# First-layer attention on eight cores: high probabilities times both value halves in one 128-column matmul

## The chip, the cores and the metric

The kernel runs on the 8 cores of one Trainium2 chip. Each core has its own engines: TensorE (PE: matmuls, with the weight loads PEld beside them), VectorE (DVE), ScalarE (ACT), GpSimd (POOL), and SyncE (SP), which only starts transfers. The metric is the device time of the slowest core, in microseconds; lower is better.

## The reference, cut to what matters

One step of a two-layer encoder trunk runs over a prompt of 1024 tokens and 64 new tokens of a running stream. Each layer mixes sparse attention and retention. The part that the change touches is the attention: for each of 8 query heads, logits over the admitted keys that an indexer selected, a softmax, and the product with the values (2 value heads, each shared by 4 query heads, 64 wide), which is then multiplied by silu of a gate:

```python
logits = jnp.einsum('bqgrd,bqkgd->bqgrk', qg, k_g).astype(jnp.float32) * ATTN_SCALE
logits = jnp.where(sel_ok[:, :, None, None, :], logits, NEG_INF)
probs = jax.nn.softmax(logits, axis=-1).astype(v_all.dtype)
out = jnp.einsum('bqgrk,bqkgd->bqgrd', probs, v_g)
...
mixed = jnp.concatenate([attn * jax.nn.silu(a_gate), ret * jax.nn.silu(r_gate)], axis=-1)
```

## The kernel before

**Who does what.** The prompt is cut into tiles of 128 tokens. Six cores have a role. Core 0 runs the first layer on all eight prompt tiles and the second layer for the last tile; the others run the first layer on fewer tiles and the second on theirs (core 1: seven tiles). Core 2 runs the 64 new tokens over 2048 old keys. Cores 3 and 7 do nothing. A layer is several stages; the change lies in the last stage of the first layer of the prompt cores, which the code marks `deferred = layer == 0 and not sampled`.

**Precision.** Matmul operands are pairs of f16 numbers, a high part and the remainder. A product `P V` is made of three f16 matmuls that add up in PSUM: high P times high V, high P times low V, low P times high V.

**The stage.** The tiles come in the order 0, 7, 6, 5, 4, 3, 2, 1; a tile t has t + 1 blocks of 128 keys. For each tile and each of 8 heads (`g` numbers tile and head) the work goes:

- `QK`: TensorE multiplies queries and keys into one PSUM buffer for up to 1024 logits (line 3136); VectorE's `maxima` (lines 3023, 3031) scales, adds the mask, writes the logits to SBUF, takes the row maximum and frees the buffer.
- `EXP`: ScalarE takes exponentials and their sum (line 2942).
- `P`: TensorE transposes up to four key blocks at once into one of three PSUM banks (line 3147); ScalarE writes the high half (line 2979), VectorE the remainder (line 3100).
- `V`: TensorE's `values` multiplies the group with the values (line 3163), three matmuls of 64 columns for each block of 128 keys.
- `MIX`: after the eighth head VectorE's `mixed` inverts the eight sums (line 3037), multiplies the tile's 512 output columns by them out of PSUM (line 3053) and then by the gate (line 3058). The result goes on into the output projection (`MT`, `out0`, `out1`, line 381), which is done a piece at a time between the heads of the next tile, and so are `T0`, `T1` (line 3192, taken by ScalarE at line 394 and VectorE at line 400), `pp0`, `pp1` (line 3198), `NORM` (line 3078) and `PIN` (line 3110). VectorE takes `out0` and `out1` at line 3072.

**The order.** One list `order` is written out ahead of all engines; every engine runs its own part of it in this order. The transposes run two groups ahead of the value products, the query-key products three heads ahead of their use. `SEL` entries are seven steps (`SELECT`) of the next tile's key selection on VectorE (lines 1180 to 1194), placed in the middle of the tiles with more than 256 keys. `W` entries are pieces of weights that are converted to f16. In one turn m of the loop that builds the list, the entries come in this order: what was made in the turn before (`TAKE`), `P` of group m + 2 (with the next `QK` behind the last group of a head), `V` of group m, `SEL`, `W`, `EXP`, `MIX`, and the pieces between the heads. A tile of more than four blocks has two groups a head, a shorter one has one.

**Buffers.** The outputs of a tile gather in one PSUM bank; two banks (`OB`) take turns by tile. SyncE loads queries and gates of tile i + 2 when tile i is mixed.

The functions that the change touches, and what calls them:

Of the kernel before, what the change touches and what calls it, by code (L numbers as in the profile page):

```python
# [33 lines left out]
P = 128  # L34
# [78 lines left out]
def build(nc, I, O):  # L113

    role = nc.values_load(I["role"][0:1, 0:1], min_val=0, max_val=CORES - 1,
                          skip_runtime_bounds_check_because="the host gives each core its number")
    with ExitStack() as shared:
        sems = []

        def sem(name):  # L120
            s = shared.enter_context(nc.semaphore(name))
            sems.append(s)
            return s

        PS = shared.enter_context(nc.psum_tensor("PS", [P, 8 * 512], mybir.dt.float32))

        common = [*(f"filled{i}" for i in range(8)), *(f"freed{i}" for i in range(8)), *(f"s_stage{i}" for i in range(4)), "whi", "wlo"]
        names = [["h_in0", "h_in1", "h_in2", "ss", "rs", "hn", "vki", "kn", "ksq", "krs", "pchain", "vhi", "khi", "twice",
                  "hhi", "gains", "gth", "gp", "kept", "s_stage4", "wlo_pool", "wscaled"],
                 ["qhi", "scored", "ready", "both", "state", "state_in", "mss", "mrs", "rot", "m1", "sq", "th",  # L130
                  "tally", "bound", "rebase", "pass", "sel", "hhi"],
                 ["sq", "th", "qss", "qrs", "ready", "both", "part_hi", "part_lo", "tally", "bound", "pass", "sc", "sel", "p_in",
                  "h_in0", "h_in1", "top", "max", "prob", "used", "phi", "rden", "mix", "nss", "nrs", "nhn",
                  "gp", "gth", "hhi", "s_stage4", "wlo_pool", "wscaled"]]
        lasting = {name: sem(name) for name in ("s_const", "s_tables", "s_bias0", "state_out", *(f"kout{j}" for j in range(3)),
                                                *(f"{x}{j}" for x in ("q_out", "g_out", "q_in", "g_in", "y_out") for j in range(2)))}
        sets = [{name: sem(f"{which}_{name}") for name in common + own_names} for which, own_names in zip("abc", names)]
        q_spill = nc.dram_tensor("q_spill", (TILES, P, 8 * P), mybir.dt.float16, kind="Internal").ap()
        g_spill = nc.dram_tensor("g_spill", (TILES, P, ATTN), mybir.dt.float32, kind="Internal").ap()
        h_spill = nc.dram_tensor("h_spill", (TILES, P, D), mybir.dt.float32, kind="Internal").ap()  # L140
        p_spill = nc.dram_tensor("p_spill", (TILES, P, D), mybir.dt.float32, kind="Internal").ap()

        def roles(n):

            core, tiles, own = ROLES[n]
            with nc.If_eq(role.val, core):
                program(nc, I, O, core, tiles, own, PS, lasting, sets, (q_spill, g_spill, h_spill, p_spill))
            if n + 1 < len(ROLES):
                with nc.Else():
                    roles(n + 1)  # L150
                    nc.sync.sem_clear(range(lasting["s_const"].num, lasting["s_const"].num + 1))
            nc.end_ifs()

        roles(0)


def program(nc, I, O, core, tiles, own_last, PS, lasting, sets, spills):
# [39 lines left out]
    with ExitStack() as ctx:  # L197
# [220 lines left out]
        for layer in range(DEPTH):  # L418
# [2240 lines left out]
            LB = Ring(bank[0:1], ring_sems[6:7])  # L2659
            if deferred:  # L2660
                OB = Ring([bank[0], bank[6]], [ring_sems[0], ring_sems[5]])
                rT = Ring([bank[j] for j in (2, 3, 7)], [ring_sems[j] for j in (2, 3, 7)])
                rS = Ring([PS[:, 2048:3072]], ring_sems[4:5])
            else:
                OB = Ring(bank[0:1], ring_sems[0:1])
                _, rT, rS = rings()
# [105 lines left out]
            for m, (g, n) in enumerate(pairs):  # L2772

                order.extend(made)
                made.clear()
                while ahead < min(m + 3, len(pairs)):
                    e, k = pairs[ahead]
                    if ("EXP", e) in late:
                        order.extend(late)
                        late.clear()  # L2780
                    order.append(("P", e, k))
                    ahead += 1
                    if k == len(groups(ORDER[work[e][0]])) - 1:
                        open_head(e + LOGITS)
                order.append(("V", g, n))
                select_at(m)
                if not deferred and m == max(len(pairs) - 4, 0):
                    order.append(("PIN", n_own - 1))

                if deferred:  # L2790
                    begun, last = pairs.index((first_of[1] + 2, 0)), pairs.index((first_of[n_own - 1], 0))
                    weights_to(max(m - begun + KT + 1, 0) if m < begun else KT + (n_pieces - KT) * (m + 1 - begun) // (last - begun))
                else:
                    weights_to(min(pieces_at(m + 1), (8, 24, n_pieces)[min(work[g][0], 2)] if n_own > 2 else n_pieces))
                if len(late) > 1:
                    order.append(late.pop(0))
                i, h = work[g]
                if n == len(groups(ORDER[i])) - 1:
                    if h == turns5 - 1:
                        order.append(("MIX", i))  # L2800
                if deferred:
                    for what in fillers_at(i, len(groups(ORDER[i])) * h + n):
                        filler(*what)
                elif n == len(groups(ORDER[i])) - 1:
                    if i == 2 and n_own > 2:
                        parts_of(LATE.get(h, ()), 0)
                    elif i >= 2:
                        parts_of(LAST.get(h, ()), i - 2)
                    if i >= 1:
                        parts_of((FIRST if i == 1 and n_own > 2 else AFTER).get(h, ()), i - 1)  # L2810
                    if len(groups(ORDER[i])) == 1:
                        order.extend(made)
                        made.clear()
# [10 lines left out]
            for turn in order:  # L2824
                kind = turn[0]
                if kind == "QK":
                    g = turn[1]
                    for c, (_, w) in enumerate(spans(length(ORDER[work[g][0]]), 1024)):
                        use["qk", g, c] = rS.next()
                elif kind == "V" and turn[2] == 0 and work[turn[1]][1] == 0:  # L2830
                    use["o", work[turn[1]][0]] = OB.next()
                elif kind == "P" or kind in ("MT", "T0", "T1") and turn[1] == n_own - 1:
# [16 lines left out]
            with nc.Block() as block:  # L2849
                @block.sync  # L2850
                def _(sp):
                    nc.sync.sem_clear(numbers(1))
                    def tile_in(i):
                        t, j = ORDER[i], i % 2

                        sp.wait_ge(S("mix"), i - 1)
                        sp.dma_start(QT[j], q_spill[t]).then_inc(q_in_landed(layer, j)[0], 16)
                        sp.dma_start(G[j], g_spill[t]).then_inc(g_in_landed(layer, j)[0], 16)

# [36 lines left out]
                    for what in order:  # L2896
                        if what[0] == "W" and what[1] + AHEAD_OF < n_pieces:
                            load_piece(sp, what[1] + AHEAD_OF)
                        elif what[0] == "MIX" and what[1] + 2 < n_own:
                            tile_in(what[1] + 2)  # L2900
                        elif what[0] == "PIN" and what[1] + 1 < n_own:
                            layer_input_in(what[1] + 1)
# [32 lines left out]
                def _(act):  # L2935
                    def exps(g):
# [1 line left out]
                        act.wait_ge(S("max"), g + 1)  # L2938
                        lg = logits(g)
                        if i >= 2:  # L2940
                            act.wait_ge(S("rden"), i - 1)
                        nc.scalar.activation(lg, lg, ACT.Exp, bias=NM[:, g % 4:g % 4 + 1],  # L2942
                                             accum_out=DEN[:, 8 * (i % 2) + h:8 * (i % 2) + h + 1]).then_inc(S("prob"), 1)

# [62 lines left out]
                def _(dve):  # L3007
                    def maxima(g):
# [21 lines left out]
                            dve.wait_ge(S("top"), g + 1)  # L3030
                        nc.vector.tensor_scalar(NM[:, g % 4:g % 4 + 1], mx[:, 0:1], -1.0, None, ALU.mult).then_inc(S("max"), 1)  # L3031

                    def mixed(i):
                        t, j = ORDER[i], i % 2
                        b, n = use["o", i], turns5
# [58 lines left out]
                    for what in order:  # L3094
# [6 lines left out]
                        elif what[0] == "W":  # L3101
                            low(dve, what[1])
                        elif what[0] == "MIX":
                            mixed(what[1])
                        elif what[0] == "SEL":
                            selection(dve, what[1], marks5, prefix5, selected[what[1]], what[2])
                        elif what[0] == "PIN":
# [9 lines left out]
                def _(pe):  # L3117
# [21 lines left out]
                    def transposed(g, n):  # L3139
# [7 lines left out]
                            last = nc.tensor.transpose(b.ap[0:k, j * P:j * P + P], logits(g)[:, kt * P:kt * P + k], ident[:])  # L3147
                        last.then_inc(b.filled, 1)

                    def values(g, n):  # L3150
                        i, h = work[g]
                        t = ORDER[i]
# [14 lines left out]
                    def part(name, u, q=None):  # L3167
# [6 lines left out]
                                last.then_inc(b.filled, 1)  # L3174
                            return
                        if name == "MT":
                            pe.wait_ge(S("mix"), u + 1)
                        if name[:2] == "T0":
                            pe.wait_ge(S("nhn"), u + 1)
                        if name == "out0":  # L3180
# [28 lines left out]
                    def gate_ahead(j):  # L3209
# [1 line left out]
                        t = tiles[gate_order[0]]  # L3211
                        _, freed = rS.sems[0]
                        pe.wait_ge(freed, rS.count)
                        w = use["o", n_own - 1]
                        pe.wait_ge(w.freed, w.n + 1)
                        for name in ("T0", "T1"):
                            w = use[name, ORDER.index(t)]
# [6 lines left out]
                    for what in order:  # L3224
# [4 lines left out]
                        elif what[0] == "P":  # L3229
                            transposed(*what[1:])  # L3230
                        elif what[0] == "V":
                            values(*what[1:])
                        elif what[0] not in ("EXP", "MIX", "SEL", "W", "NORM", "TAKE", "PIN"):
                            part(*what)

# [84 lines left out]
```

## Time and profile before

| | us |
|---|---|
| median of 3 runs (lowest, highest) | 1067.87 (1067.45, 1067.91) |
| the profiled execution: its own time | 1066.86 |
| its span, core 0 (the slowest) | 1065.1 |
| spans of cores 1, 5, 4, 6, 2 | 951.3, 892.4, 850.9, 801.9, 782.5 |
| busy on core 0: TensorE, VectorE | 935.5 (88%), 732.4 (69%) |
| busy on core 0: ScalarE, GpSimd | 547.9 (51%), 418.5 (39%) |
| value products of the stage (line 3163), first and last start | 483.5, 698.2 |
| VectorE's busy time, 480 to 700 us | 168.7 |

The profile is of one execution, taken on core 0. A span runs from the first to the last instruction. TensorE's matmuls are pipelined, so the duration written for one is longer than its distance to the next one; the distances in the timeline tell what a stream of them costs. Idle time of an engine is written with what ended it.

### The profile page before, as it was taken

What the parts mean: (1) busy time and instruction counts of PE and PEld (TensorE: products, weight loads), DVE (VectorE), ACT (ScalarE), POOL (GpSimd) and SP (SyncE); (2) the same over time, 40 slices, a digit from 0 to 9 for tenths busy, and PEclk for the clock granted to TensorE, in tenths of its full rate; (3) what the DMA queues carried; (4) which work ended last, traced back from release to release, by engine and by line L of the source; (5) the groups of instructions that cost most, each with busy time, mean ns of one, the idle gap of its engine ahead of it and who ended that gap; (6) DMA issues with size and microseconds to landing.
All of it is one profiled execution on the core that took longest, in us unless ns stands there. A gap on an engine that the chain in (4) does not pass through costs nothing. (4 is left out here: it accounts for less than half of the span.)

```text
span 1065.1 us, 16375 instructions; the slowest of 8 cores (34.1 to 1065.1 us)
## 1 busy us (share of the span) xinstructions
PE 935.5 (88%) x5844; PEld 519.7 (49%) x5844; DVE 732.4 (69%) x1478; ACT 547.9 (51%) x1039; POOL 418.5 (39%) x573
## 2 busy tenths in 40 slices
PE   4869986999999999968999989997999879997975
PEld 3534432444455555544666655543555534443542
DVE  3765877676988887846998886524565757668642
ACT  4735754984133334326667675414334446693641
POOL 1850002531344444333333332102433546888380
PEclk9989998999999999976999999999999999998999
DMA  6522102441000001005333332117343222322120
GB/s 217 166 63 89 60 11 87 141 139 59 12 21 11 20 11 60 1 10 161 103 105 129 125 125 89 61 40 238 135 141 102 72 81 89 129 99 99 59 82 23
DMA packets 52824, 92.27 MB, mean 87 GB/s; under 512 B 8448, under 2 KB 18176, under 8 KB 52736
## 3 DMA queue, kind: packets, MB, share of 16 engines
q1 hardware_dynamic: 52320, 91.06, 26.3%
q8 instruction: 48, 0.79, 0.3%
q14 instruction: 40, 0.33, 0.1%
q10 hardware_dynamic: 416, 0.09, 0.0%
HBM read 74.35 MB, written 16.78 MB: 86 GB/s over the span
## 5 line engine op out<-in xcount | busy, mean ns | idle before, releaser
L381 PE MATMUL PS<-W,H 128*128 128x512 f16 (+1 forms) x2304 | 511.0, 378 | 16.9 <-DVE U L2271 9.4
L381 PEld LDWEIGHTS PS<-W,H 128*128 128x128 f16 x2304 | 224.2, 99 | 260.0 <-DVE U L2271 11.3
L1766 PE MATMUL PS<-W,H 128*128 128x512 f16 x552 | 126.6, 385 | 5.7 <-DVE H L400 3.8
L353 ACT ACTIVATE W<-U,cols 128x512 f16<-128x512 f32 (+1 forms) x168 | 114.2, 708 | 17.3 <-DMA U<-w_chunks 12.7
L367 POOL TENSOR_SCALAR U<-U,cols 128x512 f32<-128x512 f32 (+1 forms) x84 | 74.1, 883 | 116.0 <-ACT W L353 114.4
L369 POOL TENSOR_TENSOR W<-U,W 128x512 f16<-128x512 f32 x88 | 110.4, 1255 | 7.4
L1156 DVE TENSOR_SCALAR_CACHE_REDUCE KIT<-SC,cand,rank 128x384 bf16<-128x384 f32 (+1 forms) x124 | 107.8, 869 | 3.1
L1766 PEld LDWEIGHTS PS<-W,H 128*128 128x128 f16 x552 | 54.1, 99 | 70.3 <-issue 6.6
L360 DVE SCALAR_TENSOR_TENSOR W<-U,cols,W 128x512 f16<-128x512 f32 (+1 forms) x88 | 78.0, 904 | 8.1 <-ACT W L353 7.4
L2979 ACT ACTIVATE U<-PS 128x512 f16<-128x512 f32 (+3 forms) x96 | 46.1, 488 | 53.4 <-PE PS L3147 53.4
L3100 DVE SCALAR_TENSOR_TENSOR U<-PS,U 128x512 f16<-128x512 f32 (+3 forms) x96 | 52.7, 552 | 28.6 <-ACT U L2979 28.2
L1083 ACT ACTIVATE KIT<-SC,st 128x896 bf16<-128x896 f32 (+3 forms) x62 | 67.6, 1090 | 5.8 <-POOL st L1094 3.5
L3136 PE MATMUL PS<-KP,U 128*128 128x512 f16 (+3 forms) x192 | 45.9, 352 | 16.7 <-DVE st L3023 14.9
L400 DVE SCALAR_TENSOR_TENSOR H<-PS,H 128x512 f16<-128x512 f32 x68 | 44.8, 683 | 14.2 <-ACT H L394 14.2
L2466 POOL TENSOR_TENSOR U<-U,cosT 128x1024 f32<-128x1024 f32 x8 | 18.8, 2353 | 89.3 <-DVE U L2512 89.3
L3023 DVE CUSTOM_DVE_ANT_0 KIT<-PS,SC 128x128 f32<-128x128 f32 (+7 forms) x64 | 47.9, 749 | 6.5 <-PE PS L3136 6.4
L2942 ACT ACTIVATE KIT<-KIT,st 128x128 f32<-128x128 f32 (+7 forms) x64 | 49.4, 772 | 4.2 <-DVE st L3031 4.1
L3147 PE MATMUL PS<-ident,KIT 128*128 128x128 f32 x288 | 50.0, 284 | 0.6 <-ACT KIT L2942 0.6
L2427 ACT ACTIVATE U<-PS 128x512 f32<-128x512 f32 x8 | 4.8, 597 | 84.0 <-PE PS L381 84.0
L394 ACT ACTIVATE H<-PS 128x512 f16<-128x512 f32 x68 | 38.3, 593 | 18.7 <-PE PS L1774 6.6
L2247 POOL TENSOR_SCALAR st<-st 128x8 f32<-128x8 f32 x8 | 1.6, 197 | 117.4 <-DVE st L2267 117.4
L3163 PEld LDWEIGHTS PS<-V,U 128*128 128x128 f16 x864 | 38.5, 99 | 10.8 <-DVE U L3100 2.7
(288 smaller groups left out, 1489.3 us busy)
## 6 DMA issues: line engine op xcount, KB each, us to landing
U<-w_chunks SPq DMA_DIRECT2D x176, 256.0 KB, 3.2
U<-x_prompt SPq DMA_DIRECT2D x16, 512.0 KB, 4.3
p_spill<-U SPq DMA_DIRECT2D x8, 512.0 KB, 5.0
h_spill<-U SPq DMA_DIRECT2D x8, 512.0 KB, 2.9
U<-h_spill SPq DMA_DIRECT2D x8, 512.0 KB, 4.8
KIT<-p_spill SPq DMA_DIRECT2D x8, 512.0 KB, 5.7
U<-w_kvi SPq DMA_DIRECT2D x16, 164.0 KB, 4.1
q_spill<-U SPq DMA_DIRECT2D x8, 256.0 KB, 3.3
```

The costliest lines, as they stand in the source:

```text
L353: nc.scalar.activation(hi, stage, ACT.Copy, scale=gain).then_inc(S("whi"), 1)
L360: nc.vector.scalar_tensor_tensor(lo, stage, gain, hi, ALU.mult, ALU.subtract).then_inc(S("wlo"), 1)
L367: nc.gpsimd.tensor_scalar(stage, stage, gain, 0.0, ALU.mult, ALU.add).then_inc(S("wscaled"), 1)
L369: nc.gpsimd.tensor_tensor(lo, stage, hi, ALU.subtract).then_inc(S("wlo_pool"), 1)
L381: last = nc.tensor.matmul(b.ap[0:r, 0:w], H16[:, x, k, here], slot[:, y, k, 0:w], start=k == 0 and x + y == 0, stop=k == KT - 1 and x == 1)
L1083: nc.scalar.activation(SIGNS[:, 0:length(t)], source(k), ACT.Sign, bias=bound(k), accum_out=tally(k)).then_inc(S("tally"), 1)
L1156: nc.vector.tensor_scalar(MARKS[:, 0:length(t)], tile_scores(j), cand[:, j:j + 1].bitcast(f32), rank[:, j:j + 1], ALU.is_ge, ALU.add, accu ...
L1766: last = nc.tensor.matmul(b.ap, H16[:, x, k, here], slot[:, y, k, :], start=starts and k == ks[0] and x + y == 0, stop=stops and k == ks[- ...
L2942: nc.scalar.activation(lg, lg, ACT.Exp, bias=NM[:, g % 4:g % 4 + 1], accum_out=DEN[:, 8 * (i % 2) + h:8 * (i % 2) + h + 1]).then_inc(S("pr ...
L3023: nc.vector.tensor_tensor_reduce(out=lg[:, a:a + w], in0=b.ap[:, 0:w], in1=bias, scale=HD ** -0.5 / (Q_SCALE * K_SCALE), scalar=-3e38, op0 ...
L3100: nc.vector.scalar_tensor_tensor(lo, src, P_SCALE, hi, ALU.mult, ALU.subtract).then_inc(b.freed, 1)
L3147: last = nc.tensor.transpose(b.ap[0:k, j * P:j * P + P], logits(g)[:, kt * P:kt * P + k], ident[:])
```

## The change

In the stage named above, the high half of the probabilities is multiplied with both halves of the values in one matmul of 128 columns, whose result is two groups of 64 columns; the remainder times the high half of the values adds into the first group. A head thus takes 128 columns of PSUM, four heads fill a bank, and the two banks of `OB` take turns by half tile. After every four heads VectorE adds the two column groups (a reduction over pairs) and multiplies by the inverse sums and by the gate. The second-layer code and the new tokens' core keep the old form.

```diff
             if deferred:
                 OB = Ring([bank[0], bank[6]], [ring_sems[0], ring_sems[5]])
+                HALF = HEADS // 2
...
                 i, h = work[g]
                 if n == len(groups(ORDER[i])) - 1:
-                    if h == turns5 - 1:
+                    if deferred:
+                        if h % HALF == HALF - 1:
+                            order.append(("MIX", i, h // HALF))
+                    elif h == turns5 - 1:
                         order.append(("MIX", i))
...
+                elif kind == "V" and turn[2] == 0 and deferred:
+                    if work[turn[1]][1] % HALF == 0:
+                        use["o", work[turn[1]][0], work[turn[1]][1] // HALF] = OB.next()
...
-                        sp.wait_ge(S("mix"), i - 1)
+                        sp.wait_ge(S("mix"), 2 * (i - 1) if deferred else i - 1)
...
-                        elif what[0] == "MIX" and what[1] + 2 < n_own:
+                        elif what[0] == "MIX" and what[2:] in ((), (1,)) and what[1] + 2 < n_own:
                             tile_in(what[1] + 2)
...
-                            act.wait_ge(S("rden"), i - 1)
+                            act.wait_ge(S("rden"), 2 * (i - 1) if deferred else i - 1)
...
+                    def half_mixed(i, y):
+                        j, b, first, n = i % 2, use["o", i, y], first_of[i] + HALF * y, 2 * i + y
+                        at = slice(ATTN // 2 * y, ATTN // 2 * (y + 1))
+                        den, rden = (x[:, 8 * j + HALF * y:8 * j + HALF * (y + 1)] for x in (DEN, RDEN))
+                        dve.wait_ge(S("prob"), first + HALF)
+                        nc.vector.reciprocal(rden, den).then_inc(S("rden"), 1)
+                        if i:
+                            w = use["MT", i - 1]
+                            dve.wait_ge(w.filled, w.n + 1)
+                        else:
+                            dve.wait_ge(S("ready"), 1)
+                        dve.wait_ge(S("used"), nth_group["P", first + HALF - 1, len(groups(ORDER[i])) - 1] + 1)
+                        parts_ = b.ap.rearrange("p (h x d) -> p h d x", h=HALF, x=2)
+                        mine = heads(AT[:, at], HALF, HD)
+                        nc.vector.tensor_reduce(mine, parts_, AX.X, ALU.add).then_inc(b.freed, 1)
+                        dve.wait_ge(S("rden"), n + 1)
+                        dve.wait_ge(b.freed, b.n + 1)
+                        nc.vector.tensor_tensor(mine, mine, rden.unsqueeze(2).to_broadcast([P, HALF, HD]), ALU.mult).then_inc(S("mixing"), 1)
+                        dve.wait_ge(*g_in_landed(layer, j, i // 2 + 1))
+                        dve.wait_ge(S("mixing"), n + 1)
+                        nc.vector.tensor_tensor(AT[:, at], AT[:, at], G[j][:, at], ALU.mult).then_inc(S("mix"), 1)
...
+                    def whole_values(g, n):
+                        i, h = work[g]
+                        t = ORDER[i]
+                        o = use["o", i, h // HALF]
+                        out = slice(P * (h % HALF), P * (h % HALF) + P)
+                        at = slice(HD * (h // 4), HD * (h // 4) + HD)
+                        if h % HALF == 0 and n == 0 and o.n:
+                            pe.wait_ge(o.freed, o.n)
+                        b, m = use["P", g, n], nth_group["P", g, n]
+                        pe.wait_ge(b.freed, b.n + 1)
+                        for j, kt in enumerate(groups(t)[n]):
+                            nc.tensor.matmul(o.ap[:, out].rearrange("p (x d) -> p x d", x=2), PT[m % 3][:, j * P:j * P + P], V16[:, kt, :, at],
+                                             start=kt == 0, stop=False)
+                            last = nc.tensor.matmul(o.ap[:, out.start:out.start + HD], PT[m % 3][:, 512 + j * P:512 + j * P + P], V16[:, kt, 0, at],
+                                                    start=False, stop=(kt + 1) * P == length(t))
+                        last.then_inc(S("used"), 1)
...
                         if name == "MT":
-                            pe.wait_ge(S("mix"), u + 1)
+                            pe.wait_ge(S("mix"), 2 * (u + 1) if deferred else u + 1)
...
-                        w = use["o", n_own - 1]
+                        w = use["o", n_own - 1, 1]
                         pe.wait_ge(w.freed, w.n + 1)
```

## Rows read from the trace of the kernel before

**Rows 1.** Spans of the cores, with their mean granted TensorE clock.

```profile
core 0: 1065.1 us, clock 0.966
core 1: 951.3 us, clock 0.960
```

**Rows 2.** Value products of core 0, groups by shape: busy us, mean ns, idle.

```profile
L3163 PE MATMUL PS<-V,U 128*128 128x64 f16 x864 | 41.7, 194 | 2.0 <-DVE U L3100 2.0
```

**Rows 3.** Timeline of TensorE, core 0: start us, us, instruction, idle before.

```profile
503.75 0.51 PE L3163 MATMUL PS<-V,U 128*128 128x64 f16 x12
504.10 0.63 PE L3192 MATMUL PS<-ident,U 128*128 128x128 f32 x4
...
523.39 0.51 PE L3163 MATMUL PS<-V,U 128*128 128x64 f16 x12
...
525.47 0.92 PE L3136 MATMUL PS<-KP,U 128*128 128x512 f16 x4
...
556.82 0.51 PE L3163 MATMUL PS<-V,U 128*128 128x64 f16 x12
...
587.92 0.51 PE L3163 MATMUL PS<-V,U 128*128 128x64 f16 x12
...
616.94 0.51 PE L3163 MATMUL PS<-V,U 128*128 128x64 f16 x12
...
633.28 0.60 PE L3136 MATMUL PS<-KP,U 128*128 128x512 f16 x2 [1.18 <-DVE st L3023]
```

**Rows 4.** Windows, core 0: busy us of PE, PEld, DVE, ACT, POOL; clock; DMA.

```profile
531.00:560.00 29.00, 28.03 (x291) 19.19 (x292) 27.50 (x57) 20.60 (x40) 9.97 (x10) 1.00 0.32 97
```

**Rows 5.** Timeline of VectorE, core 0: remainders and maxima after the fourth heads.

```profile
491.94 1.22 DVE L3023 CUSTOM_DVE_ANT_0 KIT<-PS,SC 128x1024 f32<-128x1024 f32 x1 [1.71 <-PE PS L3136]
...
521.91 0.68 DVE L3100 SCALAR_TENSOR_TENSOR U<-PS,U 128x512 f16<-128x512 f32 x1
...
523.77 1.08 DVE L3023 CUSTOM_DVE_ANT_0 KIT<-PS,SC 128x896 f32<-128x896 f32 x1
...
555.44 0.68 DVE L3100 SCALAR_TENSOR_TENSOR U<-PS,U 128x512 f16<-128x512 f32 x1
...
586.52 0.68 DVE L3100 SCALAR_TENSOR_TENSOR U<-PS,U 128x512 f16<-128x512 f32 x1
...
615.06 0.68 DVE L3100 SCALAR_TENSOR_TENSOR U<-PS,U 128x512 f16<-128x512 f32 x1
...
642.34 0.69 DVE L3100 SCALAR_TENSOR_TENSOR U<-PS,U 128x512 f16<-128x512 f32 x1 [1.90 <-ACT U L2979]
...
667.25 0.56 DVE L3100 SCALAR_TENSOR_TENSOR U<-PS,U 128x384 f16<-128x384 f32 x1 [2.15 <-ACT U L2979]
...
689.64 0.42 DVE L3100 SCALAR_TENSOR_TENSOR U<-PS,U 128x256 f16<-128x256 f32 x1 [1.45 <-ACT U L2979]
```

**Rows 6.** Timeline of TensorE, core 2: a stream of 128-column value products.

```profile
709.98 0.83 PE L3163 MATMUL PS<-V,U 128*128 128x128 f16 x12
710.65 0.61 PE L3147 MATMUL PS<-ident,KIT 128*128 128x128 f32 x4
```

**Rows 7.** Timeline of VectorE, core 0: the mixing of one tile and what follows.

```profile
536.04 0.19 DVE L3037 RECIPROCAL st<-st 128x8 f32<-128x8 f32 x1
536.27 0.69 DVE L3053 TENSOR_TENSOR U<-PS,st 128x512 f32<-128x512 f32 x1
537.00 0.69 DVE L3058 TENSOR_TENSOR U<-U 128x512 f32<-128x512 f32 x1
537.61 0.68 DVE L3100 SCALAR_TENSOR_TENSOR U<-PS,U 128x512 f16<-128x512 f32 x1
```

**Rows 8.** Groups by shape, VectorE: the first of core 2, the others of core 0.

```profile
L3058 DVE TENSOR_TENSOR U<-U 64x256 f32<-64x256 f32 x4 | 1.7, 420 | 0.1
...
L2267 DVE TENSOR_REDUCE st<-U 128x8 f32<-128x512 f32 x8 | 5.4, 676 | 0.4 <-ACT U L2191 0.4
...
L1188 DVE TENSOR_TENSOR_SCAN U<-U 128x512 f16<-128x512 bf16 x1 | 1.2, 1215 | 0.0
```

More of the change, by code:

```diff
@@ L133, in build @@
                   "h_in0", "h_in1", "top", "max", "prob", "used", "phi", "rden", "mix", "nss", "nrs", "nhn",
-                  "gp", "gth", "hhi", "s_stage4", "wlo_pool", "wscaled"]]
+                  "gp", "gth", "mixing", "hhi", "s_stage4", "wlo_pool", "wscaled"]]
         lasting = {name: sem(name) for name in ("s_const", "s_tables", "s_bias0", "state_out", *(f"kout{j}" for j in range(3)),
@@ L3103, in _ @@
                         elif what[0] == "MIX":
-                            mixed(what[1])
+                            if deferred:
+                                half_mixed(*what[1:])
+                            else:
+                                mixed(what[1])
                         elif what[0] == "SEL":
@@ L3231, in _ @@
                         elif what[0] == "V":
-                            values(*what[1:])
+                            if deferred:
+                                whole_values(*what[1:])
+                            else:
+                                values(*what[1:])
                         elif what[0] not in ("EXP", "MIX", "SEL", "W", "NORM", "TAKE", "PIN"):
```

## The prediction

> **What bounds the kernel now.** I read the spans of the cores first. Core 0 alone sets the time: 1065.1 us against 951.3 us for the next one [rows 1]. So the change counts through core 0's first layer. There the value products (line 3163), 864 of them, are each modelled at 194 ns [rows 2]. That figure is a latency, not a price, because matmuls are pipelined. The price is read from the timeline of TensorE, where work stands back to back: twelve value products begin at 503.75 and the next instruction at 504.10 [rows 3]. That is 350 ns for twelve pairs of weight load and 64-column matmul, or 29.2 ns a pair.
>
> The windows by stage come next. Between 531 and 560 us TensorE is busy 28.03 of 29 us and VectorE 27.50 [rows 4]. VectorE's instructions have small gaps of their own, so both are practically full there. Neither is a bystander, and an edit that moves work from one to the other must be costed on both. In the later, shorter tiles VectorE has holes: it waits 1.90 us before 642.34, in the tile of four key blocks, and 2.15 us before 667.25, in that of three [rows 5].
>
> **TensorE's side.** For each head and block of 128 keys the old code has three pairs of 64 columns; the new one has one of 128 and one of 64. Core 2's program already issues 128-column pairs on this line, with the same 128x128 f16 weights: twelve begin at 709.98 and the next instruction at 710.65 [rows 6], so 670 ns, 55.8 ns a pair. Per block: old 3 x 29.2 = 87.6 ns, new 55.8 + 29.2 = 85.0 ns. There are 864 / 3 = 288 blocks, so 288 x 2.6 ns = 0.75 us is all that TensorE gains. Both prices follow the columns (64 in 29.2, 128 in 55.8), and the columns stay 192 a block; what goes is an instruction pair, and with it some 3 ns. Where TensorE is the limit (the tiles of 8, 7, 6 and 5 blocks, 26 x 8 = 208 of the 288) this is 0.55 us; I take 0.6. The bounds: nothing (the 128-column pair is as dear as the two it replaces), and, if it cost no more than a 64-column one, 288 x 29.2 ns = 8.4 us.
>
> The Trainium skill ("TensorE: Matmul & The Clock Gate", section "Back-to-back issue gap") puts a sustained stream of pairs of weight load and matmul at about 81 ns each for 128 columns. By that the sum would have TensorE lose 288 x (81 + 29.2 - 87.6) ns = 6.5 us. The 55.8 ns of the rows above speaks against it, and the sum goes by the rows.
>
> **VectorE's side.** Once per tile the old code runs a reciprocal, a multiply out of PSUM and a multiply by the gate: from 536.04 to the next instruction at 537.61 [rows 7], 1.57 us. The parts step by 0.22, 0.73 and 0.61 us. The new code runs, twice per tile, a reciprocal, a reduction of 512 PSUM numbers to 256, and two multiplies of 256. A multiply of this line at 256 wide takes 420 ns on core 2 [rows 8], against 0.69 us at 512 [rows 7], so each narrow step is 0.27 us shorter. The reduction is not in the trace in this form. The nearest row, a reduction of 512 numbers to 8, takes 676 ns; the dearest one-pass instruction at 512 wide, a scan, takes 1215 ns [rows 8]. Reading two columns per output is not a recurrence over the row, so I take the 0.73 us step of the old multiply from PSUM, and keep +0.5 us for the upper end. Half a tile is then 0.22 + 0.73 + 0.46 + 0.34 = 1.75 us. VectorE gains 2 x 1.75 - 1.57 = 1.93 us of work per tile, 15.4 us over eight tiles.
>
> Where does it land? The second half stays at the old place, 0.18 us longer. The first half is new: 1.75 us after the fourth head, in VectorE's order ahead of the rounding remainders (line 3100) of the coming heads, for which the value products wait, and ahead of the row maxima (line 3023), which free the one buffer of logits for the next query-key products. I go tile by tile; the value group that meets the shift is the third one behind the insertion in the two-group tiles.
>
> - Eight blocks. The remainder starts at 521.91 and ends 0.68 later, at 522.59 [rows 5]; its value group starts at 523.39 [rows 3]. Slack 0.80, so 0.95 of the 1.75 us reaches TensorE. The maxima starting at 523.77 [rows 5] last 1.08, and the products that need their buffer start at 525.47 [rows 3]: slack 0.6, so 0.2 more. Cost 1.15.
> - Seven blocks. 555.44 + 0.68 = 556.12 [rows 5] against 556.82 [rows 3]: slack 0.70, cost 1.05.
> - Six blocks. 586.52 + 0.68 = 587.20 [rows 5] against 587.92 [rows 3]: slack 0.72, cost 1.03.
> - Five blocks. 615.06 + 0.68 = 615.74 [rows 5] against 616.94 [rows 3]: slack 1.20, cost 0.55.
> - Four, three and two blocks. The insertion falls right ahead of VectorE's waits of 1.90, 2.15 and 1.45 us [rows 5]. Two hide it whole; the last leaves 0.3 us on a remainder that is early. Cost nothing; without that cover it would be 1.75 each.
> - The first tile of one block. VectorE waits 1.71 us for products before 491.94 [rows 5]. Cost nothing.
>
> Sum 3.8 us. None of it is won back later in a tile: what VectorE then waits for is ScalarE's rounding, which waits for TensorE's transposes, so its holes move along with TensorE. The 0.18 us of the second half counts where the query-key products directly wait for the maxima behind it: at 633.28 with 1.18 us of waiting [rows 3], and at two like places, 0.5 us in all. In the last tile the output work of TensorE covers it. The new waits name semaphores of VectorE's own last instructions, and the counts of value groups and exponentials that are long there; the gate tile was loaded two tiles ahead. ScalarE's exponentials wait for the reciprocals of both halves of the tile before the last, as before. The queue of SyncE is moved past nothing: its loads hang on the second half.
>
> **Sum.** 3.8 + 0.5 - 0.6 = +3.7 us, on core 0's path. After the value products TensorE goes on into projections with few gaps, and the second layer of core 0 follows in order, so I let the whole of it reach the end. The profiled execution took 1066.86 us around a span of 1065.1; the median of the runs is 1067.87, 1.0 us above it. The span becomes 1068.8 and the time 1067.87 + 3.7 = 1071.6 us.
>
> **The rivals.**
>
> - *Absorbed.* VectorE's additional work falls into its holes and TensorE never waits. For it: VectorE is busy 27.50 of 29 us at its fullest, not 29 [rows 4]. Against: what is free comes after the value group that meets the delay. Time: 1067.87 - 0.75 = 1067.1, or up to 1069.7 if half is absorbed. Chance of coming out within 0.2% (2.1 us, about what a measurement of this kernel can tell from no change) 0.20.
> - *Faster.* TensorE's pairs are priced by count and not by columns: 128 columns cost what 64 do. Then 288 x 29.2 ns = 8.4 us go, 6.1 of them where TensorE is the limit, against the 4.3 of VectorE: 1066.1, and 1062 if VectorE's part hides under it. It breaks even with 4.3 / 208 = 21 ns less per block, a 128-column pair of 38 ns; core 2's 55.8 ns says no. Chance 0.07.
> - *Dear reduction.* With its strided PSUM reads it takes 1.2 us instead of 0.7. Then 0.5 more in each of four long tiles, and for the second halves 0.5 in three to seven: 1071.6 + 2.0 + 1.5 to 3.5 = 1075 to 1077. Chance 0.14.
> - *128-column pairs dearer in this stream.* If the 64-column pair behind it could not load its weights under the streaming and each block paid one more pair of 29.2 ns, 288 x 26.6 ns = 7.7 us, about 5.5 at the limit, 1077. Core 2's stream of uninterrupted pairs speaks against it. Chance 0.04. The rule of the Trainium skill's page "TensorE: Matmul & The Clock Gate" named above would come out this way too.
> - *The forecast*, 1069.9 to 1074.5: 0.55.
>
> **The numbers.** Slower by over 0.2% is above 1070.0: 0.55 + 0.14 + 0.04 = 0.73. Within: 0.20. Faster, below 1065.7: 0.07. The range for 8 in 10 takes in part of the absorbed case and of the dear reduction: 1067.0 to 1076.0.
>
> **What would show it.** In the profile after: 288 matmuls of 128 columns and 288 of 64 at the value line, four blocks taking about 340 ns to the next instruction instead of 350; sixteen reductions of about 0.7 us; VectorE's busy sum up by some 15 us; new waits of TensorE of about 1 us for a remainder after the fourth head in the four longest tiles, and none in the short ones; the last value product some 3 to 4 us later than the 698.2 us of the table above. I am wrong if the reduction is far from 0.7 us, if the 128-column pair steps by anything but 56 ns, or if the delay of the fourth head is gone by the end of its tile.

## The result, and the profile after

Over 11 runs each, the changed kernel takes 1074.17 us in the median (1071.55 to 1079.17) and the kernel before 1067.87. The ratio, which is estimated from the single runs and not from the two medians, is 1.0063, with a 95% interval of 1.0044 to 1.0081: slower, by some 0.6%. 1071.6 was forecast, a ratio of 1.0035. The direction and the range held, but the forecast lies below the interval. Medians and ratios here take undisturbed runs alone, but in some of those, of either kernel, core 0 had a mean granted clock near 0.94 instead of 0.96 and took some 9 us more (among them three of six with the pieces held, nine of 11 in the second timing of the sum in the gap, and seven of the 23 of the kernel before beside that one). The cores again, of the changed kernel [rows 1]:

```profile
core 0: 1072.6 us, clock 0.965
core 1: 953.1 us, clock 0.960
```

The value products by shape on core 0, 480 to 710 us [rows 2], and a group of four blocks in TensorE's timeline [rows 3, 6]:

```profile
L3193 PE MATMUL PS<-V,U 128*128 128x128 f16 x288 | 38.2, 223 | 2.8 <-DVE U L3129 2.8
L3195 PE MATMUL PS<-V,U 128*128 128x64 f16 x288 | 35.4, 195 | 0.0
```

```profile
587.13 0.22 PE L3193 MATMUL PS<-V,U 128*128 128x128 f16 x1
587.19 0.19 PE L3195 MATMUL PS<-V,U 128*128 128x64 f16 x1
587.22 0.22 PE L3193 MATMUL PS<-V,U 128*128 128x128 f16 x1
...
587.47 0.81 PE L381 MATMUL PS<-W,H 128*128 128x512 f16 x3
```

Four blocks step by 340 ns, as forecast, against 350 before. By the figure of the Trainium skill ("TensorE: Matmul & The Clock Gate", section "Back-to-back issue gap"; about 81 ns for a 128-column pair) it would have been, as an estimate, 4 x (81 + 29.2) = 441 ns; the trace differs from it, and the trace decides.

VectorE's three new operations, core 0, 480 to 710 us, mean ns behind the comma [rows 8]:

```profile
L3054 DVE TENSOR_REDUCE U<-PS 128x256 f32<-128x512 f32 x16 | 10.6, 660 | 0.0
...
L3060 DVE TENSOR_TENSOR U<-U 128x256 f32<-128x256 f32 x16 | 8.3, 520 | 1.7
L3057 DVE TENSOR_TENSOR U<-U,st 128x256 f32<-128x256 f32 x16 | 8.3, 518 | 1.7
```

The reduction costs 0.66 us, near the 0.69 that I took. The multiplies average 0.52 us instead of 0.42. That mean hides two kinds, which the timeline of the tile of six blocks takes apart, VectorE first and then GpSimd [rows 5, 7]:

```profile
589.12 0.17 DVE L3045 RECIPROCAL st<-st 128x4 f32<-128x4 f32 x1
589.21 0.66 DVE L3054 TENSOR_REDUCE U<-PS 128x256 f32<-128x512 f32 x1
589.97 0.43 DVE L3057 TENSOR_TENSOR U<-U,st 128x256 f32<-128x256 f32 x1
590.50 0.73 DVE L3060 TENSOR_TENSOR U<-U 128x256 f32<-128x256 f32 x1
591.16 1.37 DVE L3142 SCALAR_TENSOR_TENSOR U<-U 128x256 f16<-128x256 f32 x1
592.45 0.68 DVE L400 SCALAR_TENSOR_TENSOR H<-PS,H 128x512 f16<-128x512 f32 x1
```

```profile
590.28 0.69 POOL L367 TENSOR_SCALAR U<-U,cols 128x512 f32<-128x512 f32 x1 [2.83 <-ACT W L353]
591.05 1.20 POOL L369 TENSOR_TENSOR W<-U,W 128x512 f16<-128x512 f32 x1
```

The gate multiply starts inside GpSimd's first operation, which ends at 590.97, and ends 0.26 us after it. `PIN`'s remainder (line 3142, 0.42 us before the change) starts inside the second, which ends at 592.25, and ends 0.28 us after it. Both look long because they are held. The next in line, the remainder of `T1` (line 400), is 1.27 us late on top of the 1.75 us of new work, and TensorE's next transposes need its buffer. The waits of TensorE in the four long tiles:

```profile
525.67 0.23 PE L3193 MATMUL PS<-V,U 128*128 128x128 f16 x1 [0.83 <-DVE U L3129]
...
559.89 0.63 PE L3179 MATMUL PS<-ident,KIT 128*128 128x128 f32 x4 [1.01 <-DVE H L400]
...
593.28 0.63 PE L3179 MATMUL PS<-ident,KIT 128*128 128x128 f32 x4 [2.12 <-DVE H L400]
...
624.53 0.63 PE L3179 MATMUL PS<-ident,KIT 128*128 128x128 f32 x4 [0.38 <-DVE H L400]
```

After the wait of 2.12 us the clock falls. Windows of one us, the granted clock is the number behind GpSimd's count:

```profile
594.00:595.00 1.00, 1.00 (x11) 0.54 (x8) 0.97 (x3) 0.54 (x1) 0.00 (x0) 0.66 1.05 277
595.00:596.00 1.00, 1.00 (x4) 0.30 (x2) 0.96 (x4) 0.00 (x0) 0.00 (x0) 0.50 0.17 61
596.00:597.00 1.00, 1.00 (x5) 0.66 (x4) 0.12 (x1) 0.00 (x0) 0.00 (x0) 0.50 0.00 0
597.00:598.00 1.00, 1.00 (x8) 0.48 (x7) 0.40 (x1) 0.82 (x2) 0.00 (x0) 0.64 0.00 0
```

For 3.4 of these 4 us TensorE has 1.2 GHz instead of 2.4, which costs up to 1.7 us. It falls again at 635.3 us, for 3.4 us, after a wait of 2.47 us that stood there before too, without a fall.

Since the program order is fixed, a tile's length in the trace repeats far better than a whole run does: the two kernels that are traced twice below agree with themselves to 0.02 us in every tile and in the stage. I use it from here on: the distance from one tile's (second) reciprocal to the next, by key blocks of the tile, and the whole from the first value product to the last (the stage).

| us | first to its end | 8 | 7 | 6 | 5 | 4 | 3 | 2 | stage |
|---|---|---|---|---|---|---|---|---|---|
| before | 17.35 | 35.11 | 32.60 | 30.33 | 31.36 | 25.82 | 23.85 | 18.91 | 214.7 |
| changed | 18.00 | 36.23 | 33.76 | 34.28 | 32.00 | 26.66 | 23.97 | 19.16 | 223.4 |
| difference | 0.65 | 1.12 | 1.16 | 3.95 | 0.64 | 0.84 | 0.12 | 0.25 | 8.7 |
| forecast | 0 | 1.15 | 1.05 | 1.03 | 0.55 | 0.18 | 0.18 | 0.18 | 3.7 |

(The forecast row is without TensorE's gain, which its last figure includes.) The stage's 8.7 us are more than the 7.5 us of the two spans, and more than the medians' 6.3: the work outside the stage took 849.2 us in this trace against 850.5 in that of before, between 846.9 and 853.3 in all traces of the experiments but one, and 857.9 in that one, with no relation to their edits that I can see. The last value product starts at 707.6 us, 9.4 later than before, where 3 to 4 were forecast; 0.65 of it is a later start of the stage.

### The profile page after: what moved, and what is told of

Its sections match the earlier page's. It is cut to its first block and busy times, and to the rows that moved or that the text cites. A ratio compares the mean times of both kernels' runs of the same rounds, so it can differ in the third digit from the quotient of the medians.

```text
span 1072.6 us, 15879 instructions; the slowest of 8 cores (34.8 to 1072.6 us)
## 1 busy us (share of the span) xinstructions
PE 937.0 (87%) x5556; PEld 518.5 (48%) x5556; DVE 748.8 (70%) x1518; ACT 547.7 (51%) x1039; POOL 417.9 (39%) x573
## 5 line engine op out<-in xcount | busy, mean ns | idle before, releaser
L3179 PEld LDWEIGHTS PS<-ident,KIT 128*128 128x128 f32 x288 | 36.7, 146 | 16.4 <-issue 5.0
```

## The experiments

Each is a set of runs on all eight cores, compared with the kernel before on the same chip, so a ratio is not to 1067.87 us but to what the kernel before took there. Where an interval is wide, the trace of the stage is the better witness.

**The sums alone.** The changed kernel with 64-column matmuls.

```diff
-nc.tensor.matmul(o.ap[:, out].rearrange("p (x d) -> p x d", x=2), PT[m % 3][:, j * P:j * P + P], V16[:, kt, :, at],
-                 start=kt == 0, stop=False)
+for x in range(2):
+    nc.tensor.matmul(o.ap[:, out.start + HD * x:out.start + HD * x + HD], PT[m % 3][:, j * P:j * P + P], V16[:, kt, x, at],
+                     start=kt == 0 and x == 0, stop=False)
```

> The changed kernel, with the high half again multiplied by each value half in a matmul of its own (three pairs of 64 columns a block), the outputs in the same two column groups and VectorE's work per four heads as changed. Theory (VectorE's first half of the tile's mixing stands ahead of work that TensorE waits for): the time stays at the changed kernel's level or 0.7 us above it, 1073 to 1076 us, with the same waits after the fourth heads. Rival (the 128-column matmul with its two-part moving operand is what costs): back to 1068.

Measured: 1076.24 us, ratio 1.0057 (1.0027 to 1.0087). The tiles last 36.25, 33.78, 34.36, 32.02, 26.62, 24.01 and 19.18 us, the stage 223.6: the changed kernel's to 0.2 us, and each tile's to 0.1, with the same waits, the 2.12 included. All of the loss is in VectorE's part; the matmul form costs nothing.

**The matmuls alone.** The kernel before with the 128-column matmul. A head's second group lands on the next head's columns (the last head's product is placed one head lower), so the attention output lacks its correct sum.

```diff
+if deferred:
+    w0 = min(h * HD, ATTN - P)
+    nc.tensor.matmul(o.ap[:, w0:w0 + P].rearrange("p (x d) -> p x d", x=2), PT[m % 3][:, j * P:j * P + P], V16[:, kt, :, at],
+                     start=kt == 0, stop=False)
+    last = nc.tensor.matmul(o.ap[:, out], PT[m % 3][:, 512 + j * P:512 + j * P + P], V16[:, kt, 0, at], ...)
```

> The kernel before, with the 128-column matmul and the 64-column one per block in the deferred stage, and the mixing as before. A head's second column group lands on the next head's columns, so the sum of the groups and the exact attention output are left out. Theory: TensorE gains 288 x 2.6 ns = 0.75 us, so 1067.1 us, with about 340 ns from a group of four blocks to the next instruction. Rival (pairs priced by count): 1062 or below. Rival (the matmul form costs): 1072 to 1075.

Measured: 1067.43 us, ratio 0.9996 (0.9963 to 1.0029); every tile 0.01 to 0.11 us shorter, the stage 214.3 instead of 214.7. TensorE's gain is 0.4 us, not the 0.6 that I took. The rival that prices pairs by count is out: it needed the stage 6 us shorter.

**The sum late.** The first half's mixing after the sixth head.

```diff
-if h % HALF == HALF - 1:
-    order.append(("MIX", i, h // HALF))
+if h == (5 if n else 3) or h == 7:
+    order.append(("MIX", i, h // 7))
```

> The changed kernel, with the first half's mixing moved from the fourth to the sixth head in the tiles of two groups a head, where VectorE has its holes of 0.7 and 1.7 us; the shorter tiles keep the fourth head. Theory (placement): the waits after the fourth head in the four long tiles go, with them 5 to 6 us, 1068 to 1070 us. Rival (the 15 us of additional VectorE work land in proportion, wherever they stand): 1073 to 1075.

Measured: 1081.91 us, ratio 1.0115 (1.0068 to 1.0163); the stage 227.1 us. It got worse, and the theory as I had it fell: TensorE's waits behind the sixth head are 2.12, 2.24, 2.35 and 4.08 us, where the changed kernel has 0.36 to 2.47, and at each the clock falls. The timeline around the gap says why, VectorE and then ScalarE:

```profile
530.49 0.42 DVE L3060 TENSOR_TENSOR U<-U 128x256 f32<-128x256 f32 x1
530.83 0.68 DVE L3101 SCALAR_TENSOR_TENSOR U<-PS,U 128x512 f32<-128x512 f32 x1
533.21 1.29 DVE L3129 SCALAR_TENSOR_TENSOR U<-PS,U 128x512 f16<-128x512 f32 x2 [1.70 <-ACT U L2986]
```

```profile
531.55 1.06 ACT L2964 ACTIVATE U<-U 128x1024 f32<-128x1024 f32 x1 [3.25 <-DVE U L3101]
532.51 0.19 ACT L2964 ACTIVATION_READ_ACCUMULATOR U<-U 128x1 f32 x1
532.60 1.06 ACT L2986 ACTIVATE U<-PS 128x512 f16<-128x512 f32 x2
```

The same gap in the kernel before:

```profile
528.12 0.69 DVE L3072 SCALAR_TENSOR_TENSOR U<-PS,U 128x512 f32<-128x512 f32 x1
530.51 1.29 DVE L3100 SCALAR_TENSOR_TENSOR U<-PS,U 128x512 f16<-128x512 f32 x2 [1.70 <-ACT U L2979]
```

VectorE's residual addition of `out1` (3101, before 3072) releases ScalarE's square (2964), behind it in ScalarE's order stands the rounding (2986), and that releases VectorE's remainder (3129). The gap of 1.70 us is the time ScalarE takes between two steps of VectorE, and it is as long as before although VectorE came 1.7 us later. Work put ahead of 3101 delays the chain; work put behind it should be free, which the sum in the gap tests.

**Pieces held.** To keep GpSimd away from the mixing, no piece of weights in the turns around it.

```diff
+if (2 * work[g][1] + n if len(groups(ORDER[work[g][0]])) == 2 else 4) not in (0, 6, 7, 8, 14, 15):
     weights_to(max(m - begun + KT + 1, 0) if m < begun else KT + (n_pieces - KT) * (m + 1 - begun) // (last - begun))
```

> The changed kernel, with no piece of weights placed in the turns around the mixing of either half in the long tiles (they catch up later), so that GpSimd's work on the pieces does not stand beside VectorE's multiplies. Theory (the multiplies out of two SBUF operands are held up while GpSimd works on its pieces, which adds up to 1.2 us to the shift in the tile of six blocks): multiplies back at 0.42 us from a mean of 0.52, that tile's wait from 2.1 to about 1.1 us with no fall of the clock, 1071 to 1072.5 us. Rival (GpSimd has no part in it): 1074, multiplies as slow as before the edit.

Measured: 1085.26 us (1075.05 in the traced run), ratio 1.0147 (1.0094 to 1.0199); the stage 225.4 us. A miss: the collisions moved and did not go. The pieces that catch up later meet other instructions, and in the tiles of eight and seven blocks multiplies of 1.19 us now stand where there were 0.42, with TensorE's waits at 1.69 and 2.37 us. It says nothing of GpSimd's part as a whole.

**The sum in the gap.** The mixing right behind the addition of `out1`.

```diff
 for m, (g, n) in enumerate(pairs):
     order.extend(made)
     made.clear()
+    if deferred and work[g][1] == 6 and n == 0 and len(groups(ORDER[work[g][0]])) == 2:
+        order.append(("MIX", work[g][0], 0))
...
-                        if h % HALF == HALF - 1:
+                        if h == HALF - 1 and not n or h == HEADS - 1:
```

> The changed kernel, with the first half's mixing in the two-group tiles placed right behind VectorE's residual addition of out1 at the seventh head. In the late run it stood just ahead of it, and the trace showed that ScalarE's square (1.2 us) waits for that addition, ScalarE's rounding for the square and VectorE's remainder for the rounding: the gap of 1.70 us is a chain that VectorE itself starts. Theory: behind the addition the 1.75 us fit the gap, the additional waits of the four long tiles go, they last 35.1 to 35.4, 32.5 to 32.8, 30.3 to 30.6 and 31.3 to 31.6 us again, time 1068 to 1070. Rival (VectorE's added work lands wherever it stands): 36 and more in the longest tile, 1074 to 1080.

Measured: the long tiles last 35.08, 32.50, 30.23 and 31.31 us, all slightly under before. The stage is 216.4, 1.7 us longer than before: the first tile keeps its 0.65 and the tile of four blocks takes 0.99 more, each with a multiply beside GpSimd that lasts 1.16 and 1.19 us. VectorE's timeline, where 3103 is now the addition and 3131 the remainder:

```profile
526.94 0.69 DVE L3103 SCALAR_TENSOR_TENSOR U<-PS,U 128x512 f32<-128x512 f32 x1
527.54 0.17 DVE L3047 RECIPROCAL st<-st 128x4 f32<-128x4 f32 x1
...
528.93 0.44 DVE L3062 TENSOR_TENSOR U<-U 128x256 f32<-128x256 f32 x1
529.33 1.29 DVE L3131 SCALAR_TENSOR_TENSOR U<-PS,U 128x512 f16<-128x512 f32 x2
```

The 1.70 us of gap are gone and the remainder is on time. From `PIN`'s remainder of this tile to the remainder behind the gap it is 8.94 us in the kernel before (521.57 to 530.51), 10.61 with the sum late (522.60 to 533.21) and 8.91 here (520.42 to 529.33): the same work costs 1.67 us just ahead of the addition and nothing just behind it. At the changed kernel's place, further ahead, the tile lost 1.12. Its runs gave 1065.64 us and 0.9974 (0.9952 to 0.9997), which the stage does not explain, so it was run again.

> The kernel with the sum in the gap a second time, on another occasion. Its traced stage was 216.4 us from the first to the last value product against 214.5 in the kernel before, and yet its runs came out 0.26% below. Theory (the stage decides, the 0.26% is partly chance): ratio to the kernel before between 0.999 and 1.003. Rival (it is truly faster): 0.998 or below again.

Measured: 1077.20 us, ratio 1.006 (1.0023 to 1.0097), and the stage 216.4 us again. What differs lies outside the stage: 857.9 us in this trace against 846.9 in the first, with a granted clock of 0.81 on core 0 from 885 to 987 us, in the second layer, where the first trace has 0.97. The two timings disagree; the stage, 1.7 us longer than before, is what repeats. Whether the whole kernel is faster or slower than before stays open.

**GpSimd narrow.** GpSimd's two operations for each piece of weights work on 8 columns instead of 512, in the changed kernel and then, as a control, in the kernel before; both leave out the remainders of the other columns.

```diff
 pool.wait_ge(S("whi"), n + 1)
+stage, hi, lo = (x[:, 0:narrow] for x in (stage, hi, lo)) if narrow < 512 else (stage, hi, lo)   # narrow=8 in this stage
 nc.gpsimd.tensor_scalar(stage, stage, gain, 0.0, ALU.mult, ALU.add).then_inc(S("wscaled"), 1)
```

> The changed kernel, with GpSimd's two operations per piece of weights in the deferred stage on 8 columns instead of 512; the remainders of those weights are left out for the other columns. Theory (VectorE's instructions with two SBUF operands are held while GpSimd works): every multiply of 256 at 0.42 us, the tile of six blocks waits 1.0 us instead of 2.1 and the clock does not fall behind it, so that tile goes from 34.3 to 31.4 us; the first tile's wait goes from 1.67 to about 1.0; the tiles of eight and seven blocks stay at 36.2 and 33.7; time 1070 to 1071.5. Rival (the tile of six blocks is long for another reason): lengths as in the changed kernel, 1074.

> The kernel before the change, with GpSimd's two operations per piece of weights in the deferred stage on 8 columns instead of 512 (the remainders of those weights are left out for the other columns): the control of the same edit on the changed kernel. Theory (before the change few of VectorE's critical instructions stood beside GpSimd's work, since the multiply out of PSUM is not held by it): the stage shrinks from 214.5 by under 1.5 us, so that nearly all of the 6.0 us that the edit gave the changed kernel (223.4 to 217.4) belongs to the change. Rival (GpSimd holds VectorE up in both alike): the stage shrinks by 4 us and more.

Measured: 1069.39 us, ratio 1.0019 (0.9992 to 1.0046), and for the control 1067.41 us, ratio 0.9995 (0.9977 to 1.0013). The two multiplies average 428 and 427 ns. The wait in the tile of six blocks is 0.47 us, less than I expected:

```profile
588.23 0.63 PE L3180 MATMUL PS<-ident,KIT 128*128 128x128 f32 x4 [0.47 <-DVE H L401]
```

| us | first | 8 | 7 | 6 | 5 | 4 | 3 | 2 | stage |
|---|---|---|---|---|---|---|---|---|---|
| changed, narrow | 17.35 | 35.85 | 33.67 | 30.95 | 31.91 | 25.92 | 23.97 | 18.42 | 217.4 |
| before, narrow | 17.34 | 34.74 | 32.60 | 30.32 | 31.37 | 25.77 | 23.85 | 18.27 | 213.6 |
| difference | 0.01 | 1.11 | 1.07 | 0.63 | 0.54 | 0.15 | 0.12 | 0.15 | 3.8 |

The edit gives the changed kernel 6.0 us of the stage and the kernel before 1.1. So of the 8.7 us that the change costs in the stage, some 4.9 hang on GpSimd's work, and 3.8 are the placement less TensorE's gain, which is what the forecast of 3.7 adds up. The 4.9 are holds and what follows them: seven operations of VectorE are held in the changed kernel's stage, for 3.9 us together, against one, for 0.6 us, in the kernel before, and with GpSimd narrow the clock does not fall in the stage. How they divide into holds and falls is not measured.

**The sum twice.** A second reduction in the first half.

```diff
+if not y:
+    nc.vector.tensor_reduce(heads(AT[:, ATTN // 2:ATTN], HALF, HD), parts_, AX.X, ALU.add)
 nc.vector.tensor_reduce(mine, parts_, AX.X, ALU.add).then_inc(b.freed, 1)
```

> The changed kernel, with the reduction of the first half issued twice (the first one into columns that are free), 0.66 to 0.76 us more of VectorE at the fourth head. Theory (past the slack every further us reaches TensorE): the tiles of eight, seven, six and five blocks each grow by 0.7 to 0.8 us, or more where a longer wait is followed by a lower clock; the tiles of four to two blocks, where a gap follows, grow by 0 to 0.3; time 1077 to 1080. Rival (the waits at the fourth head are not set by VectorE's work there): lengths unchanged.

Measured: 1075.73 us, ratio 1.0091 (1.0061 to 1.0122). Against the changed kernel, tiles of eight and seven blocks +0.60 us each; six +0.09, since the wait grew by 0.34 only and the holds fell otherwise; five +3.46, with holds of 1.37 and 0.72 us now there, a wait of 2.22 and a fall of the clock; four -0.48, three and two 0.00 and 0.01. Where nothing else moves, the work past the slack is paid nearly in full, and a gap takes it in.

**The gate scaled by GpSimd.** The sum in the gap, reciprocals one turn earlier, and one of the two multiplies away from VectorE.

```diff
+elif what[0] == "RDEN":
+    pool.wait_ge(S("rden"), 2 * i + y + 1)
+    nc.gpsimd.tensor_tensor(g_half, g_half, rden.unsqueeze(2).to_broadcast([P, HALF, HD]), ALU.mult).then_inc(S("mixing"), 1)
...
-nc.vector.tensor_tensor(mine, mine, rden.unsqueeze(2).to_broadcast([P, HALF, HD]), ALU.mult).then_inc(S("mixing"), 1)
```

> As the run with the sum in the gap, and the inverse sums are multiplied into the gate by GpSimd one turn ahead (reciprocals one turn earlier on VectorE), so that VectorE's half is a reduction and one multiply, 1.2 us instead of 1.75. Theory: all tiles at or slightly under the lengths of before (35.1, 32.6, 30.3, 31.4, 25.8, 23.9, 18.9 us), time 1066.5 to 1068.5. Rival (GpSimd's new work holds up VectorE's two-operand instructions or itself comes late): tiles longer than before by 0.5 us and more, 1070 or above.

> The kernel with the gate scaled by GpSimd a second time. Its traced stage was 213.6 us against 214.5 before; its first timing had too wide an interval. Theory: ratio 0.998 to 1.001, the stage again 0.5 to 1.5 us shorter than before. Rival (GpSimd's additional work costs elsewhere): 1.003 and above.

Measured: 1066.20 us, ratio 1.0015 (0.9962 to 1.0068), and then 1067.14 us, ratio 0.9977 (0.9934 to 1.0019). The stage is 213.6 us both times, 1.0 us shorter than before. (Its reciprocals stand a turn earlier, so the lengths of its single tiles don't compare.) That is the best stage of all versions that leave nothing out; the intervals don't tell the kernel from the one before. Against the changed kernel it is 9.8 us shorter in the stage.

## Why the prediction was right, and where it was short

- *TensorE gains about 0.6 us, as pairs go by columns.* Right in kind: 340 ns for four blocks, and 0.4 us in the run of the matmuls alone.
- *The costs of VectorE's new work.* The reduction was right (0.73 step forecast, 0.76 measured from 589.21 to 589.97), and so was the half of 1.75 us where nothing holds it. The step that failed is the price of the two multiplies: "A multiply of this line at 256 wide takes 420 ns on core 2". It is 0.42 us beside an idle GpSimd, and 0.73 to 1.17 us in six of the 32 here. The old multiply by the inverse sums read PSUM and was never held in the trace of before (690 to 692 ns, eight times, three of them beside GpSimd); the new one reads the sum from SBUF. The old gate multiply had two SBUF operands and was held once, at 680.95 us, for 0.64 us. Beside the multiplies, the shift also brought line 3142 into GpSimd's operation. The run with GpSimd narrow and its control size this, with the falls of the clock, at some 4.9 us.
- *The tile sums.* 1.15, 1.05, 1.03 and 0.55 us for the long tiles; with GpSimd narrow in both kernels 1.11, 1.07, 0.63 and 0.54. In the changed kernel the third was 3.95: 2.12 us of wait and up to 1.7 of half clock. I named the value group as what waits; in three of the four tiles the transposes came first, whose bank `T1` held. The cost is nearly the same in two of them; in the tile of six blocks the wait is 0.47 us with GpSimd narrow, and the tile pays 0.63 and not the 1.03 of my sum.
- *The short tiles and the first one cost nothing.* Right for the first without GpSimd (0.01). With it the first tile's multiply took 1.16 us and the tile 0.65 more. The second halves cost 0.12 to 0.25 us where 0.18 was forecast; the tile of four blocks took 0.84, with the second fall of the clock (635.3 to 638.7 us) just ahead of it and no hold in it.
- *The holes move along with TensorE.* The conclusion held, the reason did not: the gap of 1.70 us hangs on VectorE's own addition by way of ScalarE, as the two placements of the sum showed. Had I read that chain, I would have seen that a place behind the addition is free.
- *Rivals.* Absorbed: shown to be possible in the long tiles, but only at that place. Faster, dear reduction and dearer pairs: refuted by the matmuls alone, the 660 ns and the 340 ns.
- *The range.* That 1074.17 us lies in it is partly luck: its upper end was set by the dear reduction, which did not come, and the cause that did come was not among the rivals.
- *VectorE's busy time.* It is 185.15 us between 480 and 710, against 171.85 before: 13.3 more, near the 15 of the forecast, with 3.3 us more of holds in it.

Open is why the whole kernel shows 6.3 us in the medians and the stage 8.7 in the trace. The mean granted clock of core 0 differs from run to run (0.959 to 0.970 in the 11 of the changed kernel), and only the traced run shows where.

## What to carry to other kernels

When an edit adds work to an engine that runs in order, cost it against the slack of the first thing that waits behind the insertion, and before counting an idle gap as room, follow what ends it: if the engine's own earlier instruction starts that chain, only the far side of that instruction is free. Price an instruction with two SBUF operands on VectorE with GpSimd's timeline beside it, and not from a core where GpSimd rests. Where program order is fixed, compare lengths between the same markers in two traces; here they repeat to 0.02 us, while the whole runs of the changed kernel scatter by 8.

## What the runs showed of the hardware

**VectorE held by GpSimd.** In the changed kernel the multiply at 689.98 lasts 1.17 us beside GpSimd's operation of 689.71 to 690.87 and ends 0.28 us after it; those of the fence above 0.26 and 0.28 us after. The six multiplies that are held began 0.12 to 0.28 us after a GpSimd operation; five that began before one and overlap it last 0.43 us, and two that began 0.02 us after one 0.44. All sixteen reductions, which read PSUM, last 658 to 662 ns, three of them beside GpSimd. The Trainium skill ("SBUF — State Buffer", section "SBUF: two separate sides") says that GpSimd and a VectorE operation with two SBUF inputs share a pair of ports under an exclusive lock, which the one that starts first has for its whole instruction. These rows agree: who starts first is not held, and a held one ends only behind the GpSimd operation that it started in. It ends 0.26 to 0.28 us behind it, less than the 0.42 us that it is shown with when nothing holds it.

**The clock after short waits.** In the stages of the thirteen traces TensorE had 23 waits of 2.1 to 2.5 us at full clock. With 11 of them the granted clock fell to 1.2 GHz, each time for 3.4 us, from between 0.4 us before the end of the wait and 2.1 us after it; with 12 it did not. In the wait of 4.08 us in the late run it fell 1.3 us before the end, for 6.8 us. By these counts, a wait of 2 us is a chance of about one in two of paying for it almost twice.
